# The last turn of a mixture-of-experts loop unrolled, with its own SwiGLU, combination, residual, loads and stores

## The diff under test

The loops of TensorE, ScalarE and VectorE make seven turns, and the eighth is written out after them. In it:

- the gathers after the last expert's w1, which nothing used, are gone;
- the last pair of w1 slots is loaded as two loads of 1 MB with a semaphore each, and `hidden` waits for each by itself;
- the last SwiGLU works on 256 columns (one PSUM bank) at a time, beginning when bank 4 is done, and the transposes and their copies are done in two halves, the second one inside `second`;
- the last pair's combination is cut in two: `combine_one(0)`, four products with the 64 rows of the third expert of the turn, stands between `hidden` and the first transposes of the last; `combine_one(1)`, four with the other 64 rows, stands at the end. Within each the products alternate between the upper and lower 64 rows and between PSUM banks;
- w2's last result is copied by VectorE and ScalarE, one half each, and only after those are the products of `combine_one(1)`;
- the residual is added by four products with the identity, one after the `second` of each of the turn's first two experts and two after that of the third;
- VectorE and ScalarE copy two output quarters each to SBUF, and the stores go out on the queues of SyncE and ScalarE.

```diff
@@ -353,7 +353,10 @@
         selb_ready, sel_ready, selg_ready = sem("bias_select"), sem("gather_select"), sem("combine_select")
         glu_ready, sig_ready, mid_ready, hact_ready = (
             sem("glu_ready"), sem("sig_ready"), sem("glulin_ready"), sem("hact_ready"))
-        out_ready, out_stored = sem("out_ready"), sem("out_stored")
+        out_dve, out_act, out_stored = sem("out_ready_dve"), sem("out_ready_act"), sem("out_stored")
+        tail_ld = [sem(f"last_w1_chunk{k}_loaded") for k in (6, 7)]
+        bank_full, glu_half, lin_half = sem("last_bank_full"), sem("last_glu_half"), sem("last_lin_half")
+        sig_half, mid_half, hact_half, y_other = sem("last_sig_half"), sem("last_mid_half"), sem("last_hact_half"), sem("last_y_other")
 
         def wait_filled(eng, g):
 
@@ -556,6 +559,11 @@
                     continue
                 e, part = divmod(n - NSLOT + paired(n), CHUNKS)
                 wait_used(e, 10 * e, part)
+                if n == NCH - CHUNKS + 6:
+                    for k in range(2):
+                        src = expert_w1[0, NE - 1, 6 * P:8 * P, :].rearrange("(p k) n -> p k n", k=2)[:, k, :]
+                        sp.dma_start(ringw(n % NSLOT + k, 0, SLOT), src).then_inc(tail_ld[k], 16)
+                    continue
                 sp.dma_start(slot_dst(n % NSLOT, n % CHUNKS), chunk_src(n // CHUNKS, n % CHUNKS)).then_inc(loads_of(n % 48)[0], 16)
 
             sp.wait_ge(list_ready, 1)
@@ -567,10 +575,8 @@
                     for c in (0, 2, 4, 6, 8, 9, 10, 11):
                         sp.dma_start(slot_dst(c, c), chunk_src(e, c)).then_inc(loads_of(c)[0], 16)
             for t in range(TT):
-                for w in range(2):
-                    half = slice(w * 512, (w + 1) * 512)
-                    sp.wait_ge(out_ready, 2 * t + w + 1)
-                    sp.dma_start(out[0, P * t:P * t + P, half], xh[:, t, half]).then_inc(out_stored, 16)
+                sp.wait_ge(out_dve, t + 1)
+                sp.dma_start(out[0, P * t:P * t + P, 0:512], xh[:, t, 0:512]).then_inc(out_stored, 16)
             sp.wait_ge(out_stored, 32 * TT)
 
 
@@ -914,7 +920,7 @@
                                            sel[:, t, :], start=(t == 0 and a == 0), stop=(t == 1 and a == 2))
                 mm.then_inc(t_full, 1)
 
-            def hidden(pos, c0, nth, count, selected, gathered, cols):
+            def hidden(pos, c0, nth, count, selected, gathered, cols, last=False):
 
                 pe.wait_ge(selb_ready, selected)
                 pe.wait_ge(h_used, count)
@@ -926,7 +932,9 @@
                 pe.wait_ge(t_free, gathered)
                 for k in range(8):
                     slot = (c0 + k) % NSLOT
-                    if k % 2 == 0:
+                    if last and k >= 6:
+                        pe.wait_ge(tail_ld[k - 6], 16)
+                    elif k % 2 == 0:
                         pe.wait_ge(pair_ld[slot // 2], nth[k])
                     w = ring[:, slot * SLOT:(slot + 1) * SLOT]
                     for b in range(2):
@@ -934,6 +942,8 @@
                             c = 2 * b + h
                             mm = pe.matmul(hid[h * 64:(h + 1) * 64, b, :], cols[:, k, :], w[:, c * 512:(c + 1) * 512],
                                            start=False, stop=(k == 7), skip_group_check=True)
+                        if last and k == 7 and b == 0:
+                            mm.then_inc(bank_full, 1)
                     if k < 7:
                         mm.then_inc(chunk_used, 1)
                 mm.then_inc(h_full, 1)
@@ -945,7 +955,13 @@
                     mm = pe.transpose(tbk[:, i * P:(i + 1) * P], hact[:, i // 2, (i % 2)::2], ident)
                 mm.then_inc(t_full, 1)
 
-            def second(pos, odd, c0, nth, count, turned):
+            def turn_half(b):
+                pe.wait_ge(hact_half, b + 1)
+                for i in (2 * b, 2 * b + 1):
+                    mm = pe.transpose(tbk[:, i * P:(i + 1) * P], hact[:, b, (i % 2)::2], ident)
+                mm.then_inc(t_full, 1)
+
+            def second(pos, odd, c0, nth, count, turned, last=False):
 
                 pe.wait_ge(y_used, count)
                 for h in range(2):
@@ -954,6 +970,10 @@
                               start=True, stop=False, skip_group_check=True)
                 pe.wait_ge(t_free, turned)
                 for m in range(4):
+                    if last and m == 1:
+                        turn_half(1)
+                    if last and m == 2:
+                        pe.wait_ge(t_free, turned + 1)
                     slot = (c0 + 8 + m) % NSLOT
                     pe.wait_ge(ld[slot], nth[8 + m])
                     w = ring[:, slot * SLOT:(slot + 1) * SLOT].rearrange("p (k n) -> p k n", k=2)
@@ -988,6 +1008,19 @@
                         pe.matmul(acc[t][w], gT[:, 2 * w + t, :], yab[:, w, :], start=False, stop=False,
                                   skip_group_check=True).then_inc(comb if t and w else added, 1)
 
+            def combine_one(rows_of, signal):
+
+                for t in range(2):
+                    for w in range(2):
+                        half = slice(64 * (w ^ rows_of), 64 * (w ^ rows_of) + 64)
+                        mm = pe.matmul(acc[t][w], gT[half, 2 * w + t, :], yab[half, w, :], start=False, stop=False,
+                                       skip_group_check=True)
+                        if signal:
+                            mm.then_inc(comb if t and w else added, 1)
+
+            def add_residual(t, w):
+                pe.matmul(acc[t][w], ident, xh[:, t, w * 512:(w + 1) * 512], start=False, stop=False, skip_group_check=True)
+
             for t in range(2):
                 pe.wait_ge(lo_ready[t], 1)
             wait_drained(pe, "th11")
@@ -1007,13 +1040,15 @@
                 wait_drained(pe, g)
             pe.wait_ge(pad_rows, 2)
             pe.wait_ge(b2_placed, 192)
-            with pe.Fori(0, TURNS) as it:
+            def turn(it, last=False):
+
                 use = it * 10 + 3
                 for j in range(GROUP):
                     c0 = CHUNKS * j
                     nth = [it * (16 * loads_of(c0 + k)[1]) + 16 * loads_of(c0 + k)[2] for k in range(CHUNKS)]
                     e1 = it * GROUP + (j + 1)
-                    hidden(j % 2, c0, nth, e1, e1, use, xg[:, j // 2, :, (j % 2) * SLOTS:(j % 2 + 1) * SLOTS])
+                    final = last and j == 3
+                    hidden(j % 2, c0, nth, e1, e1, use, xg[:, j // 2, :, (j % 2) * SLOTS:(j % 2 + 1) * SLOTS], final)
                     if j == 0:
                         turn_gates(use, it * 2 + 1)
                         gather(1, 0, use + 1, it * 2 + 2)
@@ -1025,19 +1060,36 @@
                         combine(it * 4 + 3, it * 10 + 4)
                         turn_gates(use, it * 2 + 2)
                         use = use + 1
+                    elif last:
+                        pe.wait_ge(y_used, NE)
+                        combine_one(0, False)
+                        turn_half(0)
                     else:
                         gather(0, 0, use, it * 2 + 3)
                         gather(0, 1, use + 1, it * 2 + 3)
                         use = use + 2
-                    turn_hidden(use, e1)
+                    if not final:
+                        turn_hidden(use, e1)
                     use = use + 1
-                    second(j % 2, j % 2, c0, nth, e1, use)
-                combine(it * 4 + 5, it * 10 + 9)
-
+                    second(j % 2, j % 2, c0, nth, e1, use, final)
+                    if last and j < 3:
+                        add_residual(*divmod(j, 2))
+                        if j == 2:
+                            add_residual(1, 1)
+                if last:
+                    pe.wait_ge(y_used, NE + 1)
+                    pe.wait_ge(y_other, 1)
+                    combine_one(1, True)
+                else:
+                    combine(it * 4 + 5, it * 10 + 9)
+
+            with pe.Fori(0, TURNS - 1) as it:
+                turn(it)
+            turn(TURNS - 1, True)
 
             pe.wait_ge(list_ready, 1)
             n_over = pe.value_load(olist[0:1, 2 * NLIST:2 * NLIST + 1], min_val=0, max_val=NLIST)
-            OU = 2 + 10 * TURNS + 1
+            OU = 2 + 10 * TURNS
             with pe.If(n_over > 0):
                 with pe.Fori(0, n_over) as i:
                     use = i * 4 + OU
@@ -1253,7 +1305,7 @@
 
             take_turn(gathered(0, 0), 1)
             take_turn(gathered(0, 1), 2, 6)
-            with act.Fori(0, TURNS) as it:
+            with act.Fori(0, TURNS - 1) as it:
                 n = 3
                 for j, takes in enumerate(([gT_all, gathered(1, 0), hT_all], [gathered(1, 1), hT_all],
                                            [gT_all, hT_all], [gathered(0, 0), gathered(0, 1), hT_all])):
@@ -1261,16 +1313,48 @@
                     for dst in takes:
                         take_turn(dst, it * 10 + n)
                         n += 1
+            base = 10 * (TURNS - 1)
```

(83 more changed lines are left out.)

## The computation

```python
SEQ, D_MODEL, D_FF, N_EXPERTS, TOP_K = 256, 1024, 1024, 32, 4

def clamped_swiglu(h):
    x_glu, x_lin = h[..., ::2], h[..., 1::2]
    x_glu = jnp.minimum(x_glu, SWIGLU_LIMIT)
    x_lin = jnp.clip(x_lin, -SWIGLU_LIMIT, SWIGLU_LIMIT)
    return x_glu * jax.nn.sigmoid(SWIGLU_ALPHA * x_glu) * (x_lin + 1.0)
...
    x = x + merged @ w_out[layer]
    hn = rmsnorm(x, norm2_g[layer])
    # moe: for each token the sum over its 4 experts e of
    #   gate_e * (clamped_swiglu(hn @ w1[e] + b1[e]) @ w2[e] + b2[e])
    x = x + moe(hn, router_w[layer], router_b[layer], expert_w1[layer], expert_b1[layer],
                expert_w2[layer], expert_b2[layer])
```

## Where the time went without the edit

| what | before |
|---|---|
| time, median of 3 runs | 1192.6 us (1191.37 to 1195.57) |
| the profiled execution's own time | 1194.19 us |
| span of the profiled execution | 1192.3 us |
| TensorE busy (PE) | 1069.5 us (90%) |
| VectorE busy (DVE) | 354.7 us (30%) |
| ScalarE busy (ACT) | 185.9 us (16%) |
| share of the chain that ended last: PE / DMA / DVE / ACT | 62% / 23% / 8% / 4% |
| one copy of w2's result, 64x512, by DVE (line 1641) | 683 ns |
| one SwiGLU step of DVE, 128x512 (line 1628) | 692 ns |
| one PSUM copy of ACT, 128x512 (line 1242) | 583 ns |
| one output store of 256 KB, issue to landing | 2.5 us |
| DMA share and rate from 1131.43 to 1167.01 us | 1.00, 425 GB/s |

### Its profile

One profiled execution on the slowest core, in us unless ns is written; L12 is line 12 of the kernel. 1 busy time (PEld: TensorE's weight loads), 2 busy tenths in 40 slices (PEclk: granted clock), 3 DMA queues, 4 the chain that ended last, 5 costly groups with the idle time before them and its releaser, 6 DMA issues.

```text
span 1192.3 us, 14568 instructions
## 1 busy us (share of the span) xinstructions
PE 1069.5 (90%) x5828; PEld 513.7 (43%) x5829; DVE 354.7 (30%) x667; ACT 185.9 (16%) x273; POOL 35.7 (3%) x28
## 2 busy tenths in 40 slices
PE   6899999969998999899999989988999899889897
PEld 5766989843333333333333333333333333333332
DVE  5998654661212121212112121212121212121212
ACT  4423543430001011000100010001000100010000
POOL 1700001010000000000000000000000000000000
PEclk9999999979999999999999999999999999999999
DMA  9422559639999999999999999999999999999995
GB/s 292 151 77 71 177 136 331 266 148 413 426 426 425 427 426 426 427 425 428 424 428 424 428 425 427 426 427 427 425 428 424 428 425 428 424 428 425 428 425 212
DMA packets 63060, 436.19 MB, mean 366 GB/s; under 512 B 6825, under 2 KB 25338, under 8 KB 30202
## 3 DMA queue, kind: packets, MB, share of 16 engines
q1 hardware_dynamic: 62088, 433.68, 88.6%
q10 hardware_dynamic: 946, 2.17, 0.6%
HBM read 434.19 MB, written 1.05 MB: 365 GB/s over the span
## 4 chain that ended last, share of the span: by engine, by line
PE 62%; DMA 23%; DVE 8%; ACT 4%; issue 2%; DVEq 0%; SPq 0%; ACTq 0%
PE ps L935 26%; DMA ring<-in_expert_w 22%; PE ps L966 14%; PE ps L913 3%; PE ps L988 3%; ACT shared L1242 3%; PE ps L624 2%; PE ps L626 2%; PE ps L625 2%; PE ps L945 2%; DVE slot_parts L428 1%; PE ps L924 1%; DMA ring<-in_w_in 1%; DVE shared L1628 1%; PE ps L822 1%
## 5 line engine op out<-in xcount | busy, mean ns | idle before, releaser
L935 PE MATMUL ps<-ring,shared 128*64 128x512 f32 x2048 | 450.0, 593 | 20.4 <-DMA ring<-in_expert_w 20.4
L935 PEld LDWEIGHTS ps<-ring,shared 128*64 128x64 f32 x2048 | 146.2, 137 | 305.9 <-issue 257.6
L966 PE MATMUL ps<-ring,shared 128*64 128x512 f32 x1024 | 228.3, 599 | 11.5 <-ACT shared L1242 11.5
L1628 DVE TENSOR_SCALAR shared<-ps 128x512 f32<-128x512 f32 x32 | 22.1, 692 | 429.7 <-PE ps L935 429.7
L1252 ACT ACTIVATE shared<-shared 128x512 f32<-128x512 f32 x32 | 20.2, 630 | 754.8 <-DVE shared L1628 754.8
L966 PEld LDWEIGHTS ps<-ring,shared 128*64 128x64 f32 x1024 | 71.6, 137 | 149.5 <-issue 134.2
L1641 DVE COPY shared<-ps 64x512 f32<-64x512 f32 x32 | 21.9, 683 | 315.9 <-PE ps L966 315.9
L988 PE MATMUL ps<-shared 128*128 128x512 f32 x128 | 59.2, 605 | 12.5 <-DVE shared L1642 12.5
L913 PE MATMUL ps<-sel,shared 128*128 128x128 bf16 x816 | 53.7, 225 | 17.5 <-ACT shared L1242 16.2
L428 DVE TENSOR_TENSOR slot_parts<-ring,slot_parts 128x2048 fp32r<-128x2048 f32 x24 | 55.9, 2331 | 38.7 <-ACT slot_parts L1076 38.7
L624 PE MATMUL ps<-u_parts,slot_parts 128*128 128x256 f32 x224 | 65.0, 290 | 2.3 <-DVE slot_parts L1323 1.3
(11 more groups left out here) (241 smaller groups left out, 793.1 us busy)
## 6 DMA issues: line engine op xcount, KB each, us to landing
ring<-in_expert_w SPq DMA_DIRECT2D x128, 2048.0 KB, 29.3
ring<-in_expert_w SPq DMA_DIRECT2D x128, 1024.0 KB, 32.0
ring<-in_w_in SPq DMA_DIRECT2D x17, 1024.0 KB, 5.9
ring<-in_w_out SPq DMA_DIRECT2D x4, 1024.0 KB, 9.1
ring<-in_w_hyena_up SPq DMA_DIRECT2D x2, 1024.0 KB, 7.5
ring<-in_w_attn_up SPq DMA_DIRECT2D x4, 512.0 KB, 13.0
xh<-in_x SPq DMA_DIRECT2D x2, 512.0 KB, 3.7
out<-xh SPq DMA_DIRECT2D x4, 256.0 KB, 2.5
```

The source lines that it names most:

```text
L935: mm = pe.matmul(hid[h * 64:(h + 1) * 64, b, :], cols[:, k, :], w[:, c * 512:(c + 1) * 512], start=False, stop=(k == 7), skip_group_check= ...
L966: mm = pe.matmul(ybk[h * 64:(h + 1) * 64, :], lhs, w[:, kk, wd * 512:(wd + 1) * 512], start=False, stop=(f == 7), skip_group_check=True)
L1628: v.tensor_scalar(glu, hid[:, :, 0::2], LIMIT, None, ALU.min).then_inc(glu_ready, 1)
```

## A guess before measuring

The weight stream bounds the kernel until 1167.01 us, so only the 25 us behind it can shrink: 3.4 - 0.4 + 0.7 + 1.8 = 5.5 us off, less perhaps 0.4, giving 1187.5 us, range 1185.0 to 1191.2.

## Timing with the edit

New time over old: 0.9976, so close to no change.

| | before | after |
|---|---|---|
| time, median of 20 runs | 1191.84 us (1190.96 to 1195.72) | 1190.20 us (1188.10 to 1193.08) |
| ratio after / before | | 0.9976, 95% interval 0.9968 to 0.9984 |
| the profiled execution's own time | 1194.19 us | 1192.16 us |
| span of the profiled execution | 1192.3 us | 1190.3 us |

The ratio is not quite that of the medians, which differ by 1.6 us (0.14%). It says 0.24% faster, 2.9 us (1.9 to 3.8 us), which is clear of no change but small enough to count as the same. The forecast had been 5.1 us off the 1192.6 us known then.

A forecast was written before the change was run, and what follows sets the result against it.

The forecast's parts named there:

- the loads would gain little behind the residual products: Last expert's w1: two residual products, near 1.8 us, fill TensorE's 1.67 us idle for loads, whether the last slot came early or not.
- w1 ends 0.3 us earlier: End of the last expert's w1 stage: near 1170.4 us instead of 1170.7.
- The way from w1 to w2: Last w1 product to w2's start, 5.74 us before: half combination 1.9 us, SwiGLU ending with it; w2 starts 3.4 us earlier.
- products on opposite 64-row halves overlap: Last pair's combination: 64-row products overlap as the 64-column ones do, so each half costs 1.9 us.
- The rival: Unrolled last turn: no overlap, halves cost 3.7 us, new code stalls TensorE some 3 us; ends 1194 us; slower given 0.07.
- w2 and its copies: Last w2: inserted transposes add 0.4 us; the last result's two copies become parallel, 0.7 us off.
- The final combination's 1.8 us: Kernel's end: the final combination falls from 3.71 to 1.9 us, taking 1.8 us off the time.
- the last store: Kernel's end: the last store takes about as long as before, after a last output copy still at 0.69 us.
- ScalarE's control path: Output stores: ScalarE's longer control path ahead of its stores takes back perhaps 0.4 us.

## Review

### Why the prediction was about right in direction and too large in size

- **That the loads would gain little behind the residual products: right in its mechanism.** In both kernels 33.2 us pass between the start of the previous expert's last w1 pair and the end of the last w1 product. With the residual products left out it was 31.7 us; with the last pair loaded as one 2 MB transfer as well, 33.1 us again. So without the residual products the split loads are worth 1.5 us, and the residual products, which take TensorE's last idle time, cost 1.5 us. The forecast that w1 ends 0.3 us earlier does not follow from its own numbers: two residual products of 0.93 us in place of 1.67 us of idle time make 0.2 us more, not 0.3 less. w1 gained nothing (0.02 us).
- **The way from w1 to w2: right.** The forecast from w1's earlier end was 3.1 us (3.4 with the 0.3), and 2.93 us came (5.74 to 2.81 us). This is the main cause of the measured gain of 2.9 us (0.24%, interval 0.16 to 0.32%): the unused gathers left the path, and with VectorE's SwiGLU done by banks, its first half ended 1.6 us after w1's last product, where the whole had ended after 2.9. With the gathers alone taken out of the kernel before, the stretch took 4.31 us, 1.43 us less, which is too little to show in the time (ratio 0.9996, interval 0.9983 to 1.0009). The other 1.50 us came with the SwiGLU by banks and the halved transposes and copy; they were not tried one by one.
- **That products on opposite 64-row halves overlap: right.** Eight instructions took 1.99 us against 3.70 us with 128 rows. The rival, that they do not overlap and that new code stalls TensorE by 3 us, a figure that no run gives, fell in both parts: TensorE showed no stall in the written-out turn.
- **w2 and its copies: near.** Forecast 0.4 us more and 0.7 us less; measured 0.6 us more and 0.7 us less, 0.12 us off in sum.
- **The final combination's 1.8 us: wrong, and this is the step that failed.** The forecast was that 1.8 us saved on TensorE would reach the end because "the last store" would take as long as before, less 0.4 us for ScalarE's control path. TensorE did save 1.7 us, and the stretch from the last combination's start to the end went from 7.20 to 7.13 us. What was saved ahead of the last copy came back behind it: 2.78 us from the last copy to the end before, 4.27 us after. With the last combination put back in one piece of 3.70 us the stretch took 6.75 us, and the time relative to the kernel before was 0.9979 against 0.9976. With all stores on one queue it was 6.98 us. No run shows the 0.4 us: on either queue the first issue began 0.04 us after its copy ended.

What holds the end of the changed kernel is its stores. The first output copy begins 1.2 us after the last combination does, in both kernels, and 5.35 us pass in both from that copy's end to the end of the span. The 1 MB of stores starts to move only some 2.7 us after the last combination begins (1183.17 to about 1185.9 us), moves at about 385 GB/s for 2.7 us, and has 1.1 us behind the last byte: 6.5 us, before any gap. The changed kernel's transfers have one gap of about 0.5 us near 1187.4 us, after two issues of 1.08 and 1.25 us. An execution with the same tail, in which no issue took over 0.63 us, had no gap and took 6.71 us, so about 0.4 of the 7.13 us go with the slow issues; why an issue is slow stays open. With the combination in one piece, copies and stores are about level: the last copy ended only 2.4 us before the end, and no store of that run landed in under 2.0 us. Halving the stored rows could not part bytes from fixed times, because it also halved the rate.

Of the forecast 5.1 us (5.5 less 0.4) the traces show 3.1. The 2.0 us between are 1.3 us at the end (1.4 forecast, 0.07 measured, with a spread of 0.4 us between executions of the same code), 0.3 us in w1 (0.3 forecast, 0.02 measured), and 0.2 us each in the way to w2 (3.1 and 2.93) and in w2 with its copies (0.3 and 0.12). The ratio's 2.9 us agree with the 3.1, while the medians differ by 1.6 us. That the median of 1190.2 us lay inside the range of 1185.0 to 1191.2 us is in part luck: the range reached to within 1.4 us of the kernel before, and 0.8 of the 2.4 us between 1192.6 and 1190.2 us came from the kernel before, whose median was 1191.84 us in the longer series. The change was too small to count as faster, which had been given 0.66.

Left over is what the residual bought. Moved to TensorE it cost 1.5 us in w1, and the last stretch took 6.71 to 7.17 us with it there against 6.89 and 7.20 us with VectorE adding it. From these numbers one may estimate that the changed kernel with the residual left on VectorE would be up to 1.5 us faster; that was not run.

### What to carry to other kernels

Before shortening the last products, ask what the stores need from the moment the first output piece is ready: if copies already come about as fast as their stores move, the gain reappears as a longer wait behind the last copy. An idle time ahead of a late load can be spent once, on extra products or on a finer load that lets the next products start earlier: here each would have used the same 1.5 us, and together they left w1's end where it was (33.19 and 33.17 us). Taking out work that looks long on an engine (4.2 us of gathers and copies here) gains only the time by which it outlasts the work beneath it (1.4 us, with SwiGLU under it). Before reading a few tenths of a microsecond out of a stretch, look at the same stretch in another execution of the same code.

### What the runs showed of the hardware

- Adjacent float32 products on opposite 64-row halves, each into another PSUM bank, overlapped: 1.99 us for eight instructions of 512 columns against 3.70 us at 128 rows.
- The issue of a store took 0.33 to 0.36 us at its shortest, and now and then much longer with the same code and spacing: up to 1.25 us in the changed kernel and 1.27 us in another execution of the same tail, but 0.63 us in a third; up to 1.00 us in the kernel before and 0.61 us in an execution of the same end; 1.29 us on a single queue. Where the last combination was one piece with stores on two queues, all four took 0.34 to 0.36 us. What makes one slow was not found.
- Stores of 64 rows instead of 128 moved at about 213 GB/s instead of 385 GB/s with the DMA share as high.
- A turn written out after a loop ran on TensorE with no idle time but its waits for other engines and for loads.
- The end of the weight stream wandered between 1174.25 and 1178.25 us over the profiled executions, whatever the change behind it, so a tail has to be read in stretches and not by the span. The last stretch still spread by 0.3 to 0.5 us between executions of the same code (7.20 and 6.89; 6.71, 7.13 and 7.17 us).
